# A fifth head slot for the experts' weights, and each head taken one place further forward

## The chip, the cores and the metric

The kernel runs on one core of a Trainium2 chip. The metric is the device time of one execution in microseconds. Before the change the median of three runs is 1368.46 us (1368.01 to 1369.26).

## The reference

Two residual layers work on a tensor `x` of 256 positions by 1024 channels, in fp32. Each layer has a mixer and a channel mixer, each followed by a layer norm. In layer 0 the channel mixer is a dense SwiGLU of width 2816, in layer 1 a mixture of 8 experts of width 3584:

```
logits = x @ router_w                       # 256 x 8
top_w  = softmax(top_k(logits, 2))          # two experts per position
ye     = (silu(x @ w_gate[e]) * (x @ w_up[e])) @ w_down[e]
out   += comb[:, e] * ye                    # e = 0..7
x      = layer_norm(ALPHA * x + out)
```

## The kernel before, in words

**Units.** All large weights lie in memory as units of 128 x 2048 fp32 (1 MB). There are 391 of them; 336 belong to the experts (8 experts of 14 chunks of 256 hidden columns, 3 units a chunk: two of gate and up, one of down). SyncE fetches them in order into eight `stage` slots. The fetch of unit k is queued behind a wait for `unit_used >= k - 7`: TensorE must have finished unit k - 8 (`fetch_expert`, L454).

**Heads and rests.** A product in nearly full fp32 is made of matmuls in fp32r on a rounded part (head) and a remainder (rest). ScalarE copies `stage` to `head` in fp32r (L590), VectorE subtracts head from stage into `rest` (L960), and TensorE then multiplies head and rest with the data's own head and rest. `rest` has eight slots over the same memory as `stage`. `head` has four slots, slot k % 4, so that the head of unit k waits for `unit_used >= k - 3`, which is unit k - 4.

**Experts.** Each expert's positions are gathered into at most 128 columns (`xg_head`, `xg_rest`). Odd experts are light: 64 positions suffice, the rest of the data lies in the upper half of `xg_head`, and a chunk takes 8 matmuls a unit. Even experts are heavy: 12 matmuls a unit (L1571 to L1573). The chunks are worked in an order written out by hand: 8 heavy ones, then light and heavy in turn, then 8 light ones. A second pass (`again`) exists for positions that find no place; the 391 unit fetches of the profile are those of one pass alone.

**Order in one chunk c.** TensorE turns the hidden values of chunk c (`turn_hidden`, L1833 heavy, L1824 light, after a wait for `hid_ready`), multiplies the two gate and up units of chunk c + 1, sometimes does a little of gathering or scattering, and multiplies the down unit of chunk c, with `fold` (L1817) between its halves where chunk c + 1 is light. ScalarE takes one head, then the head of the turned hidden values (L657, L813), then two heads, then the Silu of chunk c + 1 (L634; in light chunks a copy of the lower half, L650, and after the fold the Silu, L652). VectorE takes one rest, the rest of the turned values (L1020, L1390), two rests, then the product `hid` (L1002, L1015). Each engine works its own program strictly in order. The units that ScalarE names are `3c + 4`, then `3c + 5` and `3c + 6`; VectorE names the same.

Of the kernel before, what the change touches and what calls it, by code (L numbers as in the profile page):

```python
# [19 lines left out]
F32 = mybir.dt.float32  # L20
F32R = mybir.dt.float32r
I32 = mybir.dt.int32
U32 = mybir.dt.uint32
ALU = mybir.AluOpType
ACT = mybir.ActivationFunctionType
AX = mybir.AxisListType

P = 128
# [4 lines left out]
KD = D // P  # L33
# [9 lines left out]
EXPERTS, D_EXPERT = 8, 3584  # L43
# [5 lines left out]
UNIT = 2048  # L49
STAGE_SLOTS, HEAD_SLOTS = 8, 4  # L50
# [4 lines left out]
DENSE_UNITS, EXPERT_UNITS = 3 * DENSE_CHUNKS, 3 * EXPERT_CHUNKS  # L55
UNIT_L1 = MIX_UNITS + DENSE_UNITS
UNIT_MOE = UNIT_L1 + MIX_UNITS
N_UNITS = UNIT_MOE + EXPERTS * EXPERT_UNITS
CAP = P
# [8 lines left out]
MOE_CHUNKS = EXPERTS * EXPERT_CHUNKS  # L68
# [58 lines left out]
def build(nc, t, out):  # L127
    with ExitStack() as ctx:
        def sem(name):
            return ctx.enter_context(nc.semaphore(name))  # L130
# [5 lines left out]
        place = {"at": 0}  # L136

        def sb(name, shape, dt=F32, at=None):
            size = 4
            for n in shape[1:]:  # L140
                size *= n
            size = (size + 31) // 32 * 32
            if at is None:
                if size >= 512:
                    place["at"] = (place["at"] + 511) // 512 * 512
                at = place["at"]
                place["at"] += size
            assert at + size <= arena_bytes, (name, at, size)
            return nc.alloc_sbuf_tensor_at(name, shape, dt, offset=ARENA0 + at)

        stage = sb("stage", [P, STAGE_SLOTS, UNIT])
        rest = sb("rest", [P, STAGE_SLOTS, UNIT], F32R, at=0)
        head = sb("head", [P, HEAD_SLOTS, UNIT], F32R)
# [46 lines left out]
        def order_tile(name, shape, dt=F32):  # L200

            made = sb(name, shape, dt, at=place["order"])
            place["order"] += 512
            return made

        count = order_tile("count", [P, EXPERTS])
        key = order_tile("key", [P, EXPERTS])
# [54 lines left out]
        xg_head = sb("xg_head", [P, 2, KD, 2 * CAP], F32R, at=(arena + 511) // 512 * 512)  # L262
        assert (arena + 511) // 512 * 512 + 2 * KD * 2 * CAP * 4 <= mix_only + 512
        xt_head = sb("xt_head", [P, TT, D], F32R)
        xt_rest = sb("xt_rest", [P, TT, D], F32R)
        xg_rest = sb("xg_rest", [P, 2, KD, 2 * CAP], F32R)
        sel = sb("sel", [P, TT, 2 * CAP], F32R)
        selT = sb("selT", [P, 2, SEQ], F32R)
        xg_sum = sb("xg_sum", [P, KD, 2 * CAP], at=xT_rest_at)
# [9 lines left out]
        head_ready, rest_ready, unit_used = sem("head_ready"), sem("rest_ready"), sem("unit_used")  # L279
# [73 lines left out]
        def half_of(s):  # L353

            return 0 if s < 2 else (s - 1) % 2
# [52 lines left out]
        def expert_done(again, e):  # L408

            k0 = UNIT_MOE + again * EXPERTS * EXPERT_UNITS  # L410
            return k0 + min(3 * END[e] + 5, EXPERTS * EXPERT_UNITS)

        def down_bank(e):

            return 2 + 2 * (e % 2)
# [5 lines left out]
        def light(again, c):  # L421

            return not again and ORDER[c][0] in LIGHT
# [160 lines left out]
        def _(act):  # L584
            def split(k):

                act.wait_ge(landed[k % STAGE_SLOTS], (k // STAGE_SLOTS + 1) * 16)
                if k >= HEAD_SLOTS:
                    act.wait_ge(unit_used, k - HEAD_SLOTS + 1)
                act.activation(head[:, k % HEAD_SLOTS, :], stage[:, k % STAGE_SLOTS, :], ACT.Copy  # L590
                               ).then_inc(head_ready, 1)

            def xT_heads(k, l, name):
# [37 lines left out]
            def silu(used, banks):  # L631

                act.wait_ge(unit_used, used)
                act.activation(act_sb[:, 0:banks, :], ps[:, 0:banks, 0:FC], ACT.Silu).then_inc(act_ready, 1)  # L634
# [182 lines left out]
            def xg_gain(again, s, k):  # L817

                act.wait_ge(xg_ps, piece_of(again, s, k) + 1)
                act.activation(xg_sum[:, k, piece_cols(s)], gathered(again, s, k), ACT.Identity,  # L820
                               scale=vec(1, "ln1_g", k), bias=vec(1, "ln1_b", k)).then_inc(xg_gained_act, 1)
# [14 lines left out]
            def experts(again):  # L836
                k0 = UNIT_MOE + again * EXPERTS * EXPERT_UNITS
                g0 = CHUNK_MOE + again * MOE_CHUNKS
                if again:
                    split(k0)  # L840
                    split(k0 + 1)
                if again:
                    for k in range(KD):
                        xg_gain(again, 0, k)
                        xg_heads(again, 0, k)
                else:
                    xg_gain(again, 0, 0)
                    for k in range(0, KD, 2):
                        if k + 2 < KD:
                            xg_gain(again, 0, k + 2)  # L850
                        xg_heads(again, 0, k)
                        xg_heads(again, 0, k + 1)
                split(k0 + 2)
                split(k0 + 3)
                silu(k0 + 2, 1)
                for c in range(MOE_CHUNKS):
                    if c < MOE_CHUNKS - 1:
                        split(k0 + 3 * c + 4)
                    if light(again, c):
                        hT_light_heads(g0 + c)  # L860
                    else:
                        hT_heads(g0 + c, 1, 1)
                    if c - 1 in TURN_SEL:
                        take_selT(again, TURN_SEL[c - 1])
                    for s, k in GATHER.get(c - 1, ()):
                        xg_gain(again, s, k)
                        xg_heads(again, s, k)
                    if c - 1 in END:
                        ye_heads(again, END.index(c - 1))
                    if c < MOE_CHUNKS - 1:  # L870
                        split(k0 + 3 * c + 5)
                    if c < MOE_CHUNKS - 2:
                        split(k0 + 3 * c + 6)
                    if c < MOE_CHUNKS - 1:
                        if light(again, c + 1):
                            silu_light(chunk_gated(k0, c + 1), c + 1)
                        else:
                            silu(chunk_gated(k0, c + 1), 1)
                    if c == FLAG_AT and not again:
                        act.wait_ge(flag_ready, 1)  # L880
                        more = act.value_load(flag[0:1, 0:1], min_val=0, max_val=1)
                return None if again else more
# [39 lines left out]
            for n in range(2 * TT):  # L922
                i, cols = n // 2, slice(n % 2 * 512, n % 2 * 512 + 512)
# [24 lines left out]
        def _(dve):  # L948
# [8 lines left out]
            def split(k):  # L957

                dve.wait_ge(head_ready, k + 1)
                dve.tensor_tensor(rest[:, k % STAGE_SLOTS, :], stage[:, k % STAGE_SLOTS, :],  # L960
                                  head[:, k % HEAD_SLOTS, :].bitcast(F32), ALU.subtract).then_inc(rest_ready, 1)

            def xT_rests(k, l, name):

# [435 lines left out]
            def xg_rests(again, s, k):  # L1400

                dve.wait_ge(xg_h, piece_of(again, s, k) + 1)
                if gained_by_dve(again, s, k):
                    dve.wait_ge(xg_gained, k // 2 + 1)
                for p in SETS[s]:
                    a = p % 2
                    whole = slice(a * CAP, (a + 1) * CAP)
                    upper_cols = slice(a * CAP + HALF_CAP, (a + 1) * CAP)
                    lower_cols = slice(a * CAP, a * CAP + HALF_CAP)
                    if p in LIGHT and not again:  # L1410
                        last = dve.tensor_tensor(xg_head[:, half_of(s), k, upper_cols], xg_sum[:, k, lower_cols],
                                                 xg_head[:, half_of(s), k, lower_cols].bitcast(F32), ALU.subtract)
                    else:
                        last = dve.tensor_tensor(xg_rest[:, half_of(s), k, whole], xg_sum[:, k, whole],
                                                 xg_head[:, half_of(s), k, whole].bitcast(F32), ALU.subtract)
                last.then_inc(xg_ready, 1)

# [105 lines left out]
            for half in range(2):  # L1523
                k = slice(half * 4, half * 4 + 4)
# [43 lines left out]
        def _(pe):  # L1568
# [8 lines left out]

            def unit(k):

                return head[:, k % HEAD_SLOTS, :], rest[:, k % STAGE_SLOTS, :]  # L1580

            def to_channels(n):

# [446 lines left out]
            def experts(again):  # L2030


                k0 = UNIT_MOE + again * EXPERTS * EXPERT_UNITS
# [18 lines left out]
                def x_of(c):  # L2052

                    e = ORDER[c][0]
                    half, a = e // 2 % 2, e % 2
                    return (xg_head[:, half, :, :], xg_rest[:, half, :, :], [slice(a * CAP, (a + 1) * CAP)])

                def first_ready(c):
                    pe.wait_ge(xg_ready, piece_of(again, 0, c) + 1)
# [6 lines left out]
                for c in range(MOE_CHUNKS):  # L2066
                    e, j = ORDER[c]
                    last = c == MOE_CHUNKS - 1
# [138 lines left out]
```

## Time and profile before

| what | us |
|---|---|
| median of three runs | 1368.46 |
| the profiled execution's own time | 1367.28 |
| its span, first to last instruction | 1365.4 |
| TensorE matmuls busy | 1284.3 (94%) |
| VectorE busy | 1146.5 (84%) |
| ScalarE busy | 979.2 (72%) |
| fetches of 1024 KB units, median from issue to landing | 7.1 |

The experts' loop is the stretch from about 415 us to the end; the page's digits show TensorE and the DMA engines in their highest tenth through most of it, with the granted clock in its highest tenth too. A busy share counts the records of matmuls, which overlap: a matmul's record of 0.39 us stands at a pitch of 0.23 us. So a busy TensorE of 95% can hide time between matmuls, which is read from their start times.

### The profile page before, as it was taken

The numbers are of one execution on the slowest core, as the hardware profiler recorded it, in microseconds if no ns is written. First come the engines' busy times: TensorE is split into PE (matmuls) and PEld (weight loads), VectorE is DVE, ScalarE is ACT, GpSimd is POOL, SyncE is SP. The second block draws the span as 40 slices with busy tenths as digits, with TensorE's granted clock in tenths as the row PEclk, the third lists the DMA queues.
The fourth block names the chain that finished last, engine by engine and source line by source line (L and its number), as shares of the span: only waits on it lengthen the run. The fifth ranks groups of instructions, "written<-read, shape, count | busy, mean of one in ns | idle before, by whom it ended". The sixth has DMA issues, their size and how long they took to land.

```text
span 1365.4 us, 16254 instructions
## 1 busy us (share of the span) xinstructions
PE 1284.3 (94%) x6018; PEld 976.0 (71%) x6018; DVE 1146.5 (84%) x1076; ACT 979.2 (72%) x1020; POOL 66.5 (5%) x49
## 2 busy tenths in 40 slices
PE   9999999999988989899999999999999999999995
PEld 7977888879866867666666676666767666677653
DVE  6786644468879898899999989999998999999986
ACT  5756333356857777887888788788778878877874
POOL 2000500005001010000000000000000000000000
PEclk8998999989999999999999999999999999999998
DMA  9634655545328899999999999999999999999991
GB/s 355 258 139 139 222 186 185 185 154 185 107 79 314 318 382 368 351 369 381 398 392 385 373 353 349 376 405 392 379 382 357 346 378 407 399 374 384 402 381 64
DMA packets 59766, 421.79 MB, mean 309 GB/s; under 512 B 6897, under 2 KB 7057, under 8 KB 9505
## 3 DMA queue, kind: packets, MB, share of 16 engines
q1 hardware_dynamic: 57440, 413.16, 78.6%
q0 software_dynamic: 1856, 7.37, 1.6%
q8 instruction: 51, 0.84, 0.2%
q14 instruction: 35, 0.28, 0.1%
q10 hardware_dynamic: 384, 0.13, 0.0%
HBM read 418.02 MB, written 2.62 MB: 308 GB/s over the span
## 4 chain that ended last, share of the span: by engine, by line
PE 53%; DVE 32%; ACT 11%; issue 5%; POOL 0%; DVEq 0%; ACTq 0%; POOLq 0%
DVE rest L960 25%; PE ps L1571 12%; PE ps L1573 12%; PE ps L1572 12%; ACT head L590 9%; PE ps L1808 4%; PE ps L1810 3%; PE ps L1833 1%; PE ps L1824 1%; DVE hid L1002 1%; DVE hid L1015 1%; PE ps L1664 1%; DVE ye_rest L1423 1%; PE ps L1817 1%; PE ps L1863 1%
## 5 line engine op out<-in xcount | busy, mean ns | idle before, releaser
L960 DVE TENSOR_TENSOR rest<-stage,head 128x2048 fp32r<-128x2048 f32 x391 | 902.2, 2330 | 98.6 <-ACT head L590 96.9
L590 ACT ACTIVATE head<-stage 128x2048 fp32r<-128x2048 f32 x391 | 738.3, 1909 | 46.1 <-PE ps L1573 39.8
L1571 PE MATMUL ps<-head,xg_head 128*128 128x512 f32 x448 | 181.1, 404 | 0.0
L1808 PE MATMUL ps<-head,xg_head 128*128 128x512 f32 x448 | 180.9, 404 | 0.0
L1810 PE MATMUL ps<-rest,xg_head 128*64 128x512 f32 x448 | 175.8, 392 | 0.0
L1573 PE MATMUL ps<-head,xg_rest 128*128 128x512 f32 x448 | 175.1, 391 | 0.0
L1572 PE MATMUL ps<-rest,xg_head 128*128 128x512 f32 x448 | 174.8, 390 | 0.0
L1571 PE MATMUL ps<-head,hT_head 128*128 128x512 f32 x312 | 127.7, 409 | 0.0
L1573 PE MATMUL ps<-head,hT_rest 128*128 128x512 f32 x312 | 122.1, 391 | 0.0
L1572 PE MATMUL ps<-rest,hT_head 128*128 128x512 f32 x312 | 121.9, 391 | 0.0
L1808 PEld LDWEIGHTS ps<-head,xg_head 128*128 128x128 f32 x448 | 84.3, 188 | 38.3
L657 ACT ACTIVATE hT_head<-ps 128x256 fp32r<-128x256 f32 (+1 forms) x67 | 28.1, 419 | 114.8 <-PE ps L1833 114.8
L1571 PE MATMUL ps<-head,xT_head 128*128 128x512 f32 x240 | 96.2, 401 | 1.6 <-DVE xT_rest L1141 1.0
L1571 PEld LDWEIGHTS ps<-head,xg_head 128*128 128x128 f32 x448 | 84.1, 188 | 18.9
L1573 PEld LDWEIGHTS ps<-head,xg_rest 128*128 128x128 f32 x448 | 84.1, 188 | 18.5
L1572 PEld LDWEIGHTS ps<-rest,xg_head 128*128 128x128 f32 x448 | 84.3, 188 | 15.9
L1572 PE MATMUL ps<-rest,xT_head 128*128 128x512 f32 x240 | 94.7, 394 | 0.0
L1573 PE MATMUL ps<-head,xT_rest 128*128 128x512 f32 x240 | 94.6, 394 | 0.0
L1863 PE MATMUL ps<-head,hT_head 128*128 128x512 f32 x224 | 89.0, 397 | 0.7 <-DVE hT_head L1390 0.7
L1865 PE MATMUL ps<-rest,hT_head 128*64 128x512 f32 x224 | 88.7, 396 | 0.0
L1571 PEld LDWEIGHTS ps<-head,hT_head 128*128 128x128 f32 x312 | 58.6, 188 | 23.6 <-issue 12.0
L634 ACT ACTIVATE act_sb<-ps 128x256 f32<-128x256 f32 (+1 forms) x66 | 27.4, 416 | 65.1 <-PE ps L1573 65.0
(268 smaller groups left out, 1658.5 us busy)
## 6 DMA issues: line engine op xcount, KB each, us to landing
stage<-units SPq DMA_DIRECT2D x391, 1024.0 KB, 7.1
ln_rows<-ln_g POOLq DMA_DIRECT2D x4, 512.0 KB, 4.8
ln_rows<-ln_b POOLq DMA_DIRECT2D x4, 512.0 KB, 8.4
rel_bias_by_distance<-rb_rows POOLq DMA_DIRECT2D x1, 1536.0 KB, 10.8
xT_in<-x_channels SPq DMA_DIRECT2D x2, 512.0 KB, 6.6
xa<-x SPq DMA_DIRECT2D x1, 1024.0 KB, 20.7
bias<-rel_bias_by_distance POOLq DMA_DIRECT2D x1, 1024.0 KB, 11.6
out<-xa SPq DMA_DIRECT2D x4, 256.0 KB, 2.0
```

Source lines behind the costliest of these rows:

```text
L590: act.activation(head[:, k % HEAD_SLOTS, :], stage[:, k % STAGE_SLOTS, :], ACT.Copy).then_inc(head_ready, 1)
L634: act.activation(act_sb[:, 0:banks, :], ps[:, 0:banks, 0:FC], ACT.Silu).then_inc(act_ready, 1)
L657: act.activation(turned_head(g)[:, :, 0:banks * P], ps[:, bank, :].rearrange("p (k s) -> p k s", k=2)[:, :, 0:banks * P], ACT.Copy).then_i ...
L960: dve.tensor_tensor(rest[:, k % STAGE_SLOTS, :], stage[:, k % STAGE_SLOTS, :], head[:, k % HEAD_SLOTS, :].bitcast(F32), ALU.subtract).then ...
L1002: dve.tensor_tensor(hid[:, 0:banks, :], act_sb[:, 0:banks, :], ps[:, 0:banks, FC:2 * FC], ALU.mult).then_inc(hid_ready, 1)
L1571: pe.matmul(dst, lhs_head, rhs_head, start=start, stop=False, skip_group_check=True)
L1572: pe.matmul(dst, lhs_head, rhs_rest, start=False, stop=False, skip_group_check=True)
L1573: return pe.matmul(dst, lhs_rest, rhs_head, start=False, stop=stop, skip_group_check=True)
L1808: pe.matmul(ps[:, 0, :], x[:, n, a * CAP:(a + 1) * CAP], wh, start=(n == 0), stop=False, skip_group_check=True)
L1810: last = pe.matmul(ps[0:HALF_CAP, 0, :], x[:, n, a * CAP:a * CAP + HALF_CAP], wr, start=False, stop=False, skip_group_check=True)
L1863: pe.matmul(ps[:, bank + h, :], turned_light(g)[:, f, :], wh, start=(start and f == 0), stop=False, skip_group_check=True)
L1865: last = pe.matmul(ps[0:HALF_CAP, bank + h, :], turned_light(g)[:, f, 0:HALF_CAP], wr, start=False, stop=(stop and f == 1), skip_group_che ...
```

## The change

A fifth slot, `head5`, holds heads in the experts' first pass. `slots_of[k]` names the slot of unit k, the one used longest ago; `used_by[k]` is the unit that had it before. From the fifth unit of the experts on there are five slots, so that the head of unit k waits for unit k - 5. In the experts' loop ScalarE names `3c + 5` where it named `3c + 4`, and `3c + 6`, `3c + 7` where it named `3c + 5`, `3c + 6`; ahead of the loop it takes three heads in front of the first Silu, not two. VectorE's and SyncE's orders stay as they were. `xg_rest` is cut in two by the expert's parity; the odd half, `xg_rest2`, is written in the second pass alone and shares its memory with `head5`.

```diff
-        xg_rest = sb("xg_rest", [P, 2, KD, 2 * CAP], F32R)
+        xg_rest = sb("xg_rest", [P, 2, KD, CAP], F32R)
+        xg_rest2 = sb("xg_rest2", [P, 2, KD, CAP], F32R, at=place["at"])
+        head5 = sb("head5", [P, UNIT], F32R)
...
+        slots_of, last_user, used_by = [], {i: i - HEAD_SLOTS - 1 for i in range(HEAD_SLOTS + 1)}, []
+        for k in range(N_UNITS + EXPERTS * EXPERT_UNITS):
+            extra = UNIT_MOE + HEAD_SLOTS <= k < N_UNITS
+            slot = min(range(HEAD_SLOTS + extra), key=lambda i: last_user[i])
+            slots_of.append(slot)
+            used_by.append(last_user[slot])
+            last_user[slot] = k
+
+        def head_of(k):
+            return head5[:, :] if slots_of[k] == HEAD_SLOTS else head[:, slots_of[k], :]
...
                 act.wait_ge(landed[k % STAGE_SLOTS], (k // STAGE_SLOTS + 1) * 16)
-                if k >= HEAD_SLOTS:
-                    act.wait_ge(unit_used, k - HEAD_SLOTS + 1)
-                act.activation(head[:, k % HEAD_SLOTS, :], stage[:, k % STAGE_SLOTS, :], ACT.Copy
+                if used_by[k] >= 0:
+                    act.wait_ge(unit_used, used_by[k] + 1)
+                act.activation(head_of(k), stage[:, k % STAGE_SLOTS, :], ACT.Copy
                                ).then_inc(head_ready, 1)
...
                 split(k0 + 2)
                 split(k0 + 3)
+                split(k0 + 4)
                 silu(k0 + 2, 1)
                 for c in range(MOE_CHUNKS):
                     if c < MOE_CHUNKS - 1:
-                        split(k0 + 3 * c + 4)
+                        split(k0 + 3 * c + 5)
...
-                    if c < MOE_CHUNKS - 1:
-                        split(k0 + 3 * c + 5)
                     if c < MOE_CHUNKS - 2:
                         split(k0 + 3 * c + 6)
+                        split(k0 + 3 * c + 7)
                     if c < MOE_CHUNKS - 1:
...
-                        last = dve.tensor_tensor(xg_rest[:, half_of(s), k, whole], xg_sum[:, k, whole],
+                        dst = (xg_rest, xg_rest2)[a]
+                        last = dve.tensor_tensor(dst[:, half_of(s), k, :], xg_sum[:, k, whole],
...
-                    return (xg_head[:, half, :, :], xg_rest[:, half, :, :], [slice(a * CAP, (a + 1) * CAP)])
+                    return (xg_head[:, half, :, a * CAP:(a + 1) * CAP], (xg_rest, xg_rest2)[a][:, half, :, :],
+                            [slice(0, CAP)])
```

VectorE's `split` and TensorE's `unit` read `head_of(k)` in place of `head[:, k % HEAD_SLOTS, :]`.

## Rows read from the trace of the kernel before

**Rows 1.** The page: busy shares of the engines, and DMA in 40 slices.

```profile
PE 1284.3 (94%) x6018; PEld 976.0 (71%) x6018; DVE 1146.5 (84%) x1076; ACT 979.2 (72%) x1020; POOL 66.5 (5%) x49
...
DMA  9634655545328899999999999999999999999991
```

**Rows 2.** The page: the chain that ended last, by line.

```profile
DVE rest L960 25%; PE ps L1571 12%; PE ps L1573 12%; PE ps L1572 12%; ACT head L590 9%; PE ps L1808 4%; PE ps L1810 3%; PE ps L1833 1%; PE ps L1824 1%; DVE hid L1002 1%; DVE hid L1015 1%; PE ps L1664 1%; DVE ye_rest L1423 1%; PE ps L1817 1%; PE ps L1863 1%
```

**Rows 3.** Waits from 440 to 1330 us: total us, times, longest.

```profile
DVE rest L960 <- ACT head L590: 67.8, 116, 1.6
...
ACT head L590 <- PE ps L1573: 34.3, 40, 1.0
...
PE ps L1833 <- DVE hid L1002: 22.0, 40, 2.0
...
PE ps L1824 <- DVE hid L1015: 14.5, 36, 1.5
```

**Rows 4.** Timeline of VectorE, one pair of chunks: start us, us, what [idle before].

```profile
902.35 2.29 DVE L960 TENSOR_TENSOR rest<-stage,head 128x2048 fp32r<-128x2048 f32 x1 [0.30 <-ACT head L590]
904.56 0.42 DVE L1020 TENSOR_TENSOR hT_rest<-ps,hT_head 128x256 fp32r<-128x256 f32 x1
904.89 4.48 DVE L960 TENSOR_TENSOR rest<-stage,head 128x2048 fp32r<-128x2048 f32 x2
909.30 0.40 DVE L1015 TENSOR_TENSOR hid<-act_sb,ps 64x256 f32<-64x256 f32 x1
910.28 2.29 DVE L960 TENSOR_TENSOR rest<-stage,head 128x2048 fp32r<-128x2048 f32 x1 [0.59 <-ACT head L590]
...
912.69 4.72 DVE L960 TENSOR_TENSOR rest<-stage,head 128x2048 fp32r<-128x2048 f32 x2
917.33 0.41 DVE L1002 TENSOR_TENSOR hid<-act_sb,ps 128x256 f32<-128x256 f32 x1
```

**Rows 5.** Timeline of TensorE: the same pair, and a turn without a wait.

```profile
773.23 0.40 PE L1573 MATMUL ps<-head,hT_rest 128*128 128x512 f32 x1
773.56 0.34 PE L1824 MATMUL ps<-ident,hid 64*128 64x64 f32 x2
...
902.19 0.41 PE L1833 MATMUL ps<-ident,hid 128*128 128x128 f32 x2 [0.25 <-DVE hid L1002]
...
908.97 0.39 PE L1572 MATMUL ps<-rest,hT_head 128*128 128x512 f32 x1
909.20 0.39 PE L1573 MATMUL ps<-head,hT_rest 128*128 128x512 f32 x1
909.84 0.31 PE L1824 MATMUL ps<-ident,hid 64*128 64x64 f32 x2 [0.25 <-DVE hid L1015]
...
917.89 0.41 PE L1833 MATMUL ps<-ident,hid 128*128 128x128 f32 x2 [0.25 <-DVE hid L1002]
```

**Rows 6.** DMA share and rate in two stretches (the last two columns).

```profile
640.00:715.00 75.00, 72.61 (x310) 51.81 (x308) 69.84 (x48) 61.08 (x54) 0.00 (x0) 1.00 1.00 398
765.00:840.00 75.00, 68.48 (x313) 50.25 (x314) 66.28 (x67) 61.82 (x67) 0.00 (x0) 1.00 0.94 358
```

**Rows 7.** A unit's fetch, issued by SyncE, and the landings from 880 to 950 us.

```profile
897.55 0.33 SPq L459 DMA_DIRECT2D stage<-units  x1
...
DMA to landing us min/median/max: 6.5/7.6/9.7
```

**Rows 8.** Timeline of ScalarE in the same pair.

```profile
902.92 3.72 ACT L590 ACTIVATE head<-stage 128x2048 fp32r<-128x2048 f32 x2
906.66 0.60 ACT L650 ACTIVATE lower_half<-ps 64x512 fp32r<-64x512 f32 x1
...
908.35 1.90 ACT L590 ACTIVATE head<-stage 128x2048 fp32r<-128x2048 f32 x1
```

**Rows 9.** The first Silu of the experts, and the product behind it.

```profile
411.98 0.38 ACT L634 ACTIVATE act_sb<-ps 128x256 f32<-128x256 f32 x1 [0.42 <-PE ps L1573]
...
414.35 0.42 DVE L1002 TENSOR_TENSOR hid<-act_sb,ps 128x256 f32<-128x256 f32 x1
```

More of the change, by code:

```diff
@@ L960, in split @@
                 dve.tensor_tensor(rest[:, k % STAGE_SLOTS, :], stage[:, k % STAGE_SLOTS, :],
-                                  head[:, k % HEAD_SLOTS, :].bitcast(F32), ALU.subtract).then_inc(rest_ready, 1)
+                                  head_of(k).bitcast(F32), ALU.subtract).then_inc(rest_ready, 1)
             def xT_rests(k, l, name):
@@ L1578, in unit @@
             def unit(k):
-                return head[:, k % HEAD_SLOTS, :], rest[:, k % STAGE_SLOTS, :]
+                return head_of(k), rest[:, k % STAGE_SLOTS, :]
             def to_channels(n):
```

## The prediction, made before the result was known

> **What bounds the kernel now.** I read the busy shares first, then the chain of waits, the table of waits, the timelines of one pair of chunks engine by engine, and last the DMA. The shares show TensorE at 94% and the DMA engines in their highest tenth from about 480 us on [rows 1]: two resources near their end, and the experts' loop, two thirds of the span, is where both are. The chain says what joins them: a quarter of it is VectorE making rests and 9% ScalarE making heads [rows 2]. So TensorE is not alone on the path. The table of waits gives the order of cause: VectorE waits 67.8 us in 116 places for a head, and TensorE waits 22.0 + 14.5 = 36.5 us in 76 places for `hid`, the product that VectorE makes behind its rests [rows 3].
>
> One pair, heavy and light, shows how. VectorE gets its first head 0.30 us late at 902.35, works a rest, the turned values and two rests without a gap, and only then comes to `hid` at 909.30 [rows 4]. TensorE's last matmul before the turn started at 909.20 and the turn at 909.84 [rows 5]. The next half is alike: rest at 910.28 after 0.59 us of waiting, `hid` at 917.33, turn at 917.89 [rows 4, 5]. A late head thus delays three rests, these delay `hid`, and `hid` delays TensorE. The cycle lasts 917.89 - 902.19 = 15.70 us. It holds six units of 1.049 MB, 401 GB/s.
>
> **The wait that goes.** Each head is taken one unit earlier in ScalarE's program. With five slots the head of unit k waits for unit k - 5, and standing one place forward it waits for the same unit at the same place as its predecessor did. No new wait for TensorE arises: the 34.3 us that ScalarE waits there [rows 3] stay and only change their unit. What VectorE wants has been made one head ago, so the 67.8 us should nearly vanish. Instructions neither come nor go: 391 heads and 391 rests before and after.
>
> Is VectorE then quick enough? From start to start a rest takes 2.21 us, the turned values 0.33, two rests 4.41, in the second half rest and turned values 2.41 and two rests 4.41 again [rows 4]; with 0.33 for each `hid`, as for the turned values, the pair needs 2.21 + 0.33 + 4.41 + 0.33 + 2.41 + 4.41 + 0.33 = 14.43 us. TensorE's own need: matmuls stand 0.23 us apart (908.97, 909.20), and a turn without a wait starts 0.33 after the last matmul, 0.10 more than a pitch [rows 5]. At 909.20 to 909.84 it is 0.64, of which 0.31 is avoidable; the other turn, with the same 0.25 us of recorded wait, counts the same. So TensorE needs 15.70 - 0.62 = 15.08 us, and VectorE with 14.43 is no longer behind it.
>
> Over the loop: 36.5 us of recorded wait; a matmul's record overlaps the next by 0.39 - 0.23 = 0.16 us, so the true gap is larger by 76 x 0.16 = 12.2; of it 76 x 0.10 = 7.6 stays. 36.5 + 12.2 - 7.6 = **41 us** can go. That is the upper bound of this part; its lower bound is 0, if something else turns out to be late at the same places. I take it whole, since the pair's sum leaves VectorE 0.6 us to spare, and look for the next thing late.
>
> **What is late next: the transfers.** A head taken earlier needs its unit landed earlier, and the fetch does not move: it still waits for unit k - 8. Take the tightest place, ScalarE's second head before the copy of the lower half. That copy stands at 906.66, the two heads ahead of it start at 902.92, so the second starts at 902.92 + 3.72 - 1.90 = 904.74 [rows 8]. The unit that will stand there after the change now has its head at 908.35 [rows 8] and was issued at 897.55 [rows 7]. It has 10.8 us today and will have 904.74 - 897.55 = 7.2 us. Landings around it take 6.5 to 9.7 us, in the median 7.6 [rows 7]. So this head will wait 0.4 us in the median pair even at the old pace; at 0.62 us a pair less, half of it between issue and head, 0.7 us. Behind it in order stand the copy of the lower half, the fold and TensorE, which has almost nothing spare there. In such pairs the gain of 0.62 would be used up nearly whole.
>
> The rate says the same. A pair in 15.08 us wants 6 x 1.049 / 15.08 = 417 GB/s. In the stretch from 640 to 715 us the DMA engines are busy all the time and move 398 GB/s; from 765 to 840, with gathers among the chunks, they are busy 94% and move 358 [rows 6]. Three more stretches are like the first, 204 us together, so 279 / 15.7 = 18 pairs are plain. These have 18 x 0.62 = 11 us of the 41, and I let them keep 3 (bounds: none, if 398 is the ceiling; 11, if a fuller queue moves 417). The other 30 us lie where there is room in the rate, 358 against 398 being 10%, but where transfers also come in bursts and the same tight head stands in each pair; I let them keep 60%, 18 us (bounds 5 and 30). Sum of what stays: 3 + 18 = **21 us**.
>
> A DMA page's rule bears on this. The stretch at full share moved 398 GB/s [rows 6]. The Trainium skill (SBUF — State Buffer, "Summary: rules for kernel authors") says to reckon transfers from HBM into SBUF at about 358 GB/s, bound by the HBM; by that rule the experts' fetches would already be at their end and the gain 0. The trace moves more than that for 75 us, so the rule does not hold for this core, and the chance I give "no change" does not come from it. The Trainium skill (HBM Reference, "Specifications (TRN2)") puts a core that streams alone at about 425 GB/s; by that a pair's 6.29 MB would take an estimated 14.8 us, less than TensorE's 15.08, and the whole 41 us would stay. The 398 speaks against it, and the case is the first rival below.
>
> **Edits that cost nothing.** The third head ahead of the first Silu pushes that Silu from 411.98 by at most 1.90 us, to end by 414.26; its reader, `hid`, starts at 414.35 because VectorE is busy with rests until then [rows 9]. Without that cover it would cost up to 1.9 us once. Halving `xg_rest` moves addresses only: its even half is written and read as before, by the same instructions. The extra `head5` is read as any other slot. SyncE's issues are neither moved nor changed; they come sooner only as TensorE does.
>
> **Result of the sum.** The profiled execution took 1367.28 us; 1367.28 - 21 = 1346.3. The median of the runs is 1.2 above it, so 1347.5. I say **1347 us**.
>
> **Rivals.**
> 1. *The whole 41 us stays.* The queue of fetches moves more when it is fuller, the tight head finds its unit, and TensorE is the bound: 1368.5 - 41 = 1327. For it: the DMA share is 94% in the gather stretches. Against it: 398 GB/s at a share of 1.00 [rows 6], with 417 wanted in plain pairs.
> 2. *No change.* The DMA share is in its highest tenth from 480 us on; if 398 GB/s is an end for all, and gather stretches run at 358 because of slow transfers and not for want of requests, every microsecond VectorE wins is waited for at the landing. 1365 to 1371. Against it: the waits before heads in the table are TensorE's, not the DMA's [rows 3]. It is also how it would look if late heads were not what makes `hid` late.
> 3. *Slower.* ScalarE, in order, now stands before the Silu and the copy of the lower half waiting for a landing, where before only a later unit would have been late. Place: the second head before L650, once a pair, 52 pairs. Price: each microsecond of wait there is a microsecond of TensorE. It decides against the change when the wait exceeds 41 / 52 = 0.79 us a pair on average, that is landings of 7.2 - 0.3 + 0.8 = 7.7 us at this place over the whole loop; the median of the plain stretch is 7.6 [rows 7], near it, but landings are quicker where TensorE is slower. At 8.0 us in the mean it would be 52 x 0.3 = 16 us over, 1384.
>
> **Chances.** Forecast 0.63 (its own range 1336 to 1360), the whole gain 0.14, no change 0.14, slower 0.09. Range for 8 in 10: 1328 to 1366; it leaves out the slower case and most of no change. A measurement of this kernel tells about 0.2% (2.7 us) from nothing. Faster by more: 0.63 + 0.14 and a little of the third case, 0.79; within: 0.12; slower: 0.09.
>
> **What the profile after would show.** VectorE's wait for heads in the loop falls from 67.8 us to under 15; if it stays, the first step is wrong. TensorE's waits for `hid` fall from 36.5 to under 12. New rows appear: ScalarE's heads waiting for the fetches, 10 to 30 us in total, mostly before L650, and TensorE's wait for the fold grows. The rate in the loop rises by about 2.5%, with the share of the plain stretches at 1.00 and their pairs at 15.4 to 15.6 us; pairs with gathers lose most. The prediction is wrong if plain pairs reach 15.1 us (rival 1), if waits for fetches pass 40 us (rivals 2 and 3), or if TensorE's waits for `hid` vanish and the time stands.

## The result, and the profile after

The changed kernel takes 1323.35 us in the median of four runs (1322.85 to 1327.34), the kernel before 1368.24: a ratio of 0.9677, 95% interval 0.9658 to 0.9697. It is 44.9 us faster. The forecast was 1347, with 1328 as the lower end: the sign was right, the size was not. What came is the first rival, the whole 41 us, and 4 more.

The page of the changed kernel: span, busy shares, DMA and rate in 40 slices, the chain by line.

```profile
span 1321.1 us, 16253 instructions
...
PE 1270.2 (96%) x6018; PEld 975.6 (74%) x6018; DVE 1142.5 (86%) x1076; ACT 977.1 (74%) x1020; POOL 66.6 (5%) x49
...
DMA  9633655544335899999999999999999999999992
GB/s 354 280 128 127 206 216 188 183 178 154 111 143 184 328 360 416 371 382 405 409 403 401 401 387 367 390 415 413 395 393 378 380 403 421 411 391 399 416 396 88
...
PE ps L1586 17%; PE ps L1588 16%; PE ps L1587 16%; PE ps L1823 6%; PE ps L1825 6%; ACT head L604 5%; DVE rest L974 4%; DMA stage<-units 4%; PE ps L1878 3%; PE ps L1880 3%; PE ps L1832 2%; PE ps L1961 1%; PE ps L1848 1%; PE ps L1839 1%; DMA rel_bias_by_distance<-rb_rows 1%
```

The instruction counts are those of before [rows 1]; nothing was saved in work. The chain changed its owner: VectorE's rests held 25% of it [rows 2], now 4%, and TensorE's matmuls stand in their place. Fetches appear in it with 4%: they were not there before.

The changed kernel's waits from 440 to 1290 us (us in total, times, longest; lines moved by 14 or 15: L604 is the head, L664 the copy of the lower half, L1832 the fold, L1848 the heavy turn):

```profile
ACT head L604 <- PE ps L1588: 26.8, 39, 0.7
...
DVE hid L1029 <- ACT act_sb L666: 19.7, 42, 1.3
...
PE ps L1832 <- ACT lower_half L664: 11.5, 14, 1.4
...
ACT head L604 <- DMA stage<-units: 5.6, 16, 0.5
...
PE ps L1848 <- DVE hid L1016: 2.3, 2, 1.9
```

VectorE's wait for heads, 67.8 us in [rows 3], has no row any more. TensorE's waits for `hid` are 2.3 us, not 36.5. VectorE now waits for the Silu, that is, it is early. Heads wait 5.6 us for fetches.

One pair, as in [rows 4, 5, 8]. TensorE of the changed kernel:

```profile
864.03 0.38 PE L1848 MATMUL ps<-ident,hid 128*128 128x128 f32 x2
...
869.42 0.45 PE L1832 MATMUL ps<-lower_half,ident_r 64*64 64x512 f32 x1
...
871.05 0.39 PE L1588 MATMUL ps<-head,hT_rest 128*128 128x512 f32 x1
871.37 0.33 PE L1839 MATMUL ps<-ident,hid 64*128 64x64 f32 x2
...
878.85 0.39 PE L1880 MATMUL ps<-rest,hT_head 128*64 128x512 f32 x1
879.08 0.38 PE L1848 MATMUL ps<-ident,hid 128*128 128x128 f32 x2
```

The pair lasts 879.08 - 864.03 = 15.05 us; 15.08 had been worked out for a TensorE that waits for nothing. The turns stand 0.32 and 0.23 us behind the last matmul, where one was 0.64. ScalarE in the next pair shows the tight place:

```profile
879.52 0.38 ACT L671 ACTIVATE hT_head<-ps 128x256 fp32r<-128x256 f32 x1
879.78 1.92 ACT L604 ACTIVATE head<-stage 128x2048 fp32r<-128x2048 f32 x1
882.10 1.92 ACT L604 ACTIVATE head<-stage 128x2048 fp32r<-128x2048 f32 x1 [0.39 <-DMA stage<-units]
884.04 0.60 ACT L664 ACTIVATE lower_half<-ps 64x512 fp32r<-64x512 f32 x1
```

The chain that ended last, in order of time, has the fetch that this head waits for, from its issue to its landing:

```profile
874.85 7.22 DMA stage<-units
```

The head waits 0.39 us for a landing that took 7.22: the wait that the prediction had named, at its place. But heads wait for a fetch in 16 places of the loop, not in each of the 52 pairs that the prediction counted, and the longest wait is 0.5 us.

### The profile page after: what moved, and what is told of

It is laid out like the page before. It is cut to its first block, busy times and chain, and to the rows that moved or that the text cites. A ratio compares the mean times of both kernels' runs of the same rounds, so it can differ in the third digit from the quotient of the medians.

```text
span 1321.1 us, 16253 instructions
## 1 busy us (share of the span) xinstructions
PE 1270.2 (96%) x6018; PEld 975.6 (74%) x6018; DVE 1142.5 (86%) x1076; ACT 977.1 (74%) x1020; POOL 66.6 (5%) x49
## 4 chain that ended last, share of the span: by engine, by line
PE 77%; DVE 8%; ACT 7%; DMA 6%; issue 2%; POOL 0%; SPq 0%; ACTq 0%; DVEq 0%
PE ps L1586 17%; PE ps L1588 16%; PE ps L1587 16%; PE ps L1823 6%; PE ps L1825 6%; ACT head L604 5%; DVE rest L974 4%; DMA stage<-units 4%; PE ps L1878 3%; PE ps L1880 3%; PE ps L1832 2%; PE ps L1961 1%; PE ps L1848 1%; PE ps L1839 1%; DMA rel_bias_by_distance<-rb_rows 1%
## 5 line engine op out<-in xcount | busy, mean ns | idle before, releaser
L604 ACT ACTIVATE head<-stage 128x2048 fp32r<-128x2048 f32 x391 | 741.0, 1912 | 49.6 <-PE ps L1588 32.0
```

The lines of the kernel that those rows point to most:

```text
L604: act.activation(head_of(k), stage[:, k % STAGE_SLOTS, :], ACT.Copy).then_inc(head_ready, 1)
```

## Experiments

**The slot alone.** ScalarE's order of before, five slots:

```diff
-                split(k0 + 4)
...
-                        split(k0 + 3 * c + 5)
+                        split(k0 + 3 * c + 4)
...
-                        split(k0 + 3 * c + 6)
-                        split(k0 + 3 * c + 7)
+                        split(k0 + 3 * c + 5)
+                        split(k0 + 3 * c + 6)
```

> The changed kernel with ScalarE's order of before: five head slots, but each head stands where it stood. Theory 1 (what counted was the head behind the Silu, late in ScalarE's order; VectorE waited for it 0.30 and 0.59 us in the pair of rows 4): the slot alone lets the third head start up to 0.9 us sooner, where VectorE was hardly waiting, so the time stays at 1360 to 1368 us and VectorE's waits for heads stay above 50 us. Rival (what counted was ScalarE's 34.3 us of waiting for a free slot): at least half of the gain is there, under 1346 us, and VectorE's waits for heads are halved.

1365.54 us, ratio 0.9981 (0.9970 to 0.9992): 2 to 3 us of the 45, as the first theory expected. The table of waits from 440 to 1330 us:

```profile
DVE rest L974 <- ACT head L604: 69.0, 99, 1.6
```

ScalarE no longer waits for a slot (the table has no such row), yet VectorE waits as long as before, and TensorE waits 38.5 us for `hid` where it waited 36.5. The timeline of ScalarE says where the won time went:

```profile
896.61 1.90 ACT L604 ACTIVATE head<-stage 128x2048 fp32r<-128x2048 f32 x1
900.33 0.39 ACT L648 ACTIVATE act_sb<-ps 128x256 f32<-128x256 f32 x1 [1.82 <-PE ps L1588]
900.61 1.91 ACT L604 ACTIVATE head<-stage 128x2048 fp32r<-128x2048 f32 x1
```

It is idle for 1.82 us in front of the Silu, and the head that VectorE wants still stands behind it.

**The order alone.** The forward heads in four slots (`extra = False`).

> The changed kernel with four head slots as before: each head one place further forward, but it waits for unit k - 4. Theory 1: the last head in front of each Silu now waits for the same matmul as the Silu, so each Silu starts a head (1.9 us) later, of which TensorE's down unit hides 0.4 to 0.9 us; 1.0 to 1.5 us over 112 chunks, against 45 won: 1430 to 1490 us. Rival (the order alone makes the gain, the slot is not needed): 1323 to 1335 us.

1433.32 us, 1.0474 (1.0451 to 1.0496). From 440 to 1290 us:

```profile
ACT head L604 <- PE ps L1588: 145.0, 135, 2.5
```

Without the slot, the last head before each Silu waits for the matmul that the Silu waits for. The order alone costs 66 us and the slot alone brings 2 to 3: the slot makes the idle time, the order uses it.

**A stage slot less, before and after.** `STAGE_SLOTS` 7 in place of 8.

> The kernel before with seven stage and rest slots instead of eight, so that each fetch is issued one unit later, about 2.6 us. Theory 1 (before the change no head was near its landing: 10.8 us from issue to head in rows 7 and 8 against landings of 7.6): 8.2 us still suffice nearly everywhere, time within 5 us of 1368, ScalarE's waits for fetches under 10 us in total. Rival (the transfers were already at their end, 398 GB/s at full share): over 10 us slower and ScalarE waits for fetches over 30 us.

> The changed kernel with seven stage and rest slots instead of eight: each fetch is issued one unit later. The head in front of the lower half's copy then has some 4.5 us instead of 7 and no landing was under 4.6. Theory 1 (the changed kernel lives just inside the landings): ScalarE waits 1 to 2.5 us a pair for fetches, TensorE waits behind it, 50 to 120 us slower than the changed kernel, 1373 to 1445 us, slower than the kernel before with seven. Rival (a head that waits for its landing is mostly hidden by the down units): under 15 us slower than the changed kernel, 1323 to 1338.

The kernel before with seven: 1369.17 us, 1.0012 (1.0000 to 1.0025), heads waiting for fetches 2.5 us in all. The changed kernel with seven: 1408.98 us in the median of only two executions, which lie 15 us apart, 1.0296 (1.0230 to 1.0362). That is 87 us slower than the 1322.43 us of the changed kernel when it ran again. In both cases the first theory was right. The waits over the whole loop, 440 to 1400 us:

```profile
ACT head L604 <- DMA stage<-units: 101.7, 137, 2.4
PE ps L1832 <- ACT lower_half L664: 79.3, 49, 3.1
```

In the changed kernel with eight slots the same two rows, from 440 us to the end of its loop, are 5.6 and 12.0 us. So heads wait 96 us longer for their landings and TensorE 67 us longer for the copy. The profiled execution took 1416.45 us, 94 more than the 1322.85 with eight slots. The other 27 us are in the busy time of TensorE, for nearly as many matmuls (the loop with seven slots, then with eight; the columns are length, busy time of TensorE, its weight loads, VectorE, ScalarE and GpSimd, granted clock, DMA share, GB/s):

```profile
440.00:1400.00 960.00, 875.37 (x3742) 633.62 (x3742) 832.25 (x667) 736.39 (x681) 8.42 (x5) 0.97 0.92 351
440.00:1303.00 863.00, 847.93 (x3732) 619.10 (x3732) 827.16 (x666) 724.84 (x679) 8.43 (x5) 1.00 0.98 389
```

The granted clock is 0.97 in the one and 1.00 in the other: where TensorE waits more often, stretches at the lower of its two levels (1.2 and 2.4 GHz) come in between. In sum the late landings of this run cost about their own length in time, as the slower rival had it, but in two ways: about seven tenths as waits of TensorE, three tenths as matmuls at the lower clock. What was wrong was how late the landings are with eight slots. Before the change no gain from the eighth slot can be told from noise; after it, the kernel without it is slower than the kernel before.

**What the queues can move.** The changed kernel without one of its three products in the heavy chunks of the experts (`lean[0]` is set ahead of them).

```diff
+                if lean[0]:
+                    return pe.matmul(dst, lhs_rest, rhs_head, start=False, stop=stop, skip_group_check=True)
                 pe.matmul(dst, lhs_head, rhs_rest, start=False, stop=False, skip_group_check=True)
```

> The changed kernel without one of the three products (weights' head by the data's rest) in the heavy chunks of the experts, so its output lacks that term. TensorE's need for a plain pair falls from 15.08 by 12 matmuls of 0.227 us to 12.4 us, VectorE's stays at 14.43; something other than TensorE must set the pace. Theory 1 (398 GB/s was what the kernel asked for, not what the queues can move): the rate in the loop rises over 410 GB/s, plain pairs take 14.5 to 15.0 us, the whole 1290 to 1312 us. Rival (a ceiling near 400 GB/s): the rate stays at 399 to 402 GB/s, heads wait for fetches, and the time is within 5 us of the changed kernel, 1318 to 1328.

The expectation names the product wrongly. In `three` the left side is the data and the right side the weights, so what the edit leaves out is the weights' rest by the data's head: its trace has matmuls on `head,xg_head` and on `head,xg_rest` in the heavy chunks, and none on `rest,xg_head`. The number of matmuls left out is the one expected, and TensorE still waits for every rest, so the argument stands.

1299.72 us, 0.9498 (0.9481 to 0.9515), 22.7 us below the changed kernel. One plain pair of it (a pair without gathers or scatters; columns as above), 75 us of its loop, and 660 us of it:

```profile
640.90:655.30 14.40, 12.61 (x53) 8.63 (x54) 14.40 (x11) 12.71 (x12) 0.00 (x0) 1.00 1.01 427
...
1150.00:1225.00 75.00, 65.63 (x283) 45.51 (x283) 75.00 (x58) 65.43 (x58) 0.00 (x0) 1.00 1.01 427
...
600.00:1260.00 660.00, 579.89 (x2432) 401.78 (x2431) 649.45 (x512) 571.97 (x525) 0.00 (x0) 0.97 1.00 410
```

The pair takes 14.40 us, a little below the 14.5 expected and what the prediction had worked out for VectorE (14.43), and VectorE is busy for all of it. The queues bring 427 GB/s, over one pair and over 75 us. So 398 was not their end. Six units in 14.40 us would be 437 GB/s; in this kernel heads wait 15.3 us for fetches from 440 to 1290 us, so that 427 may be near the end, which was not tested.

**The other way to the same time.** In the kernel before, VectorE makes `hid` in front of the last of its two rests. ScalarE and the slots are untouched.

```diff
-                    if c < MOE_CHUNKS - 2:
-                        split(k0 + 3 * c + 6)
                     if c < MOE_CHUNKS - 1:
                         if light(again, c + 1):
                             hidden_light(g0 + c + 1)
                         else:
                             hidden(g0 + c + 1, 1)
+                    if c < MOE_CHUNKS - 2:
+                        split(k0 + 3 * c + 6)
```

> The kernel before, with one edit on VectorE alone: the product hid of chunk c + 1 stands in front of the last of the two rests and not behind it. ScalarE's order and the four head slots are those of before. Theory 1 (a late head costs time only because hid stands behind three rests): TensorE's 36.5 us of waits for hid fall to under 12, VectorE's waits for heads stay near 65, and the time is 1323 to 1340 us; the second gate unit's rest comes 0.3 to 0.7 us nearer to its use. Rival (the fifth slot and the forward heads are needed, since VectorE as a whole is paced by late heads): 1355 to 1368 us, with TensorE waiting for rests instead.

1327.24 us, 0.9694 (0.9679 to 0.9708): nearly the whole gain with four slots. Its waits, 440 to 1330 us:

```profile
DVE rest L960 <- ACT head L590: 4.7, 7, 1.6
...
PE ps L1833 <- DVE hid L1002: 0.5, 1, 0.5
```

TensorE's waits for `hid` fell as expected. VectorE's waits for heads were expected to stay near 65 us and fell to 4.7: a rest moved behind `hid` covers the time in which the head behind the Silu is made. So the late head was a cost only together with three rests in front of `hid`; either can be moved. The expectation for the rival, 1355 us or more, was clearly missed: the fifth slot is one way to the gain, not a condition for it.

**Further on.** In ten light chunks where ScalarE has a gather or an expert's result as well, the second head goes behind the copy of the lower half:

```diff
+LATE = (15, 17, 35, 45, 47, 63, 73, 75, 91, 103)
...
                 act.activation(lower_half[:, :], ps[HALF_CAP:P, 0, :], ACT.Copy).then_inc(lower_taken, 1)
+                if between is not None:
+                    split(between)
```

> The changed kernel once more, as the measure for the next one on the same chip: 1322 to 1328 us.

> The changed kernel, where in ten light chunks (those in which ScalarE also gathers or takes an expert's result) the second head in front of the lower half's copy is taken behind that copy. Theory 1 (TensorE is the bound but for these folds, which wait 0.2 to 1.5 us each for the lower half, 12.5 us in all): 3 to 10 us faster than the changed kernel, 1313 to 1320 us. Rival (the transfers set the pace now, at 399 GB/s and a share of 0.99): no change, 1321 to 1327 us.

> The changed kernel with the second head behind the lower half's copy in all light chunks from the tenth on to the last of the alternating ones, not in ten only. Theory 1 (in plain chunks the copy is on time by 0.3 us, so that moving the head only makes the Silu behind it late): slower than with ten, 1320 to 1335 us. Rival (the head that waits for its landing in front of the copy costs 0.2 us and more in each pair): as fast or faster than with ten, 1310 to 1319 us.

The changed kernel once more 1322.43 us (1320.48 to 1325.05), with the ten chunks 1318.78 (1318.02 to 1320.17; 0.9642 of before, 0.9629 to 0.9655). With all light chunks up to the 104th 1320.82 (0.9651, 0.9638 to 0.9664). That is 2.0 us more than with ten, but the intervals overlap: the run does not show a difference, and it decides for neither theory. With ten, TensorE's wait for the copy falls (440 to 1290 us):

```profile
PE ps L1837 <- ACT lower_half L665: 3.5, 5, 1.7
```

The changed kernel had 11.5 us there; 8.0 us of wait less bought 3.7 us. This is the fastest version that ran and leaves nothing out.

Last, both edits together, `hid` in front of the last rest and the ten chunks:

> The changed kernel with both edits: hid in front of the last of the two rests on VectorE, and in ten light chunks the second head behind the lower half's copy. Theory 1 (after the change hid no longer waits behind rests: TensorE waits 2.3 us for it over the loop): the sooner hid adds nothing to the 1318.8 us of the ten chunks alone, 1316 to 1321 us. Rival (each of the two ways to get hid sooner covers chunks that the other misses, such as the first ones, where TensorE still waits up to 1.9 us): 1309 to 1315 us.

1324.22 us, 0.9680 (0.9667 to 0.9693): both expectations missed, it is 5.4 us slower than the ten chunks alone. VectorE and TensorE in a heavy chunk with a scatter, whose next chunk is light:

```profile
593.27 0.41 DVE L1021 TENSOR_TENSOR hid<-act_sb,ps 128x256 f32<-128x256 f32 x1
593.60 4.48 DVE L979 TENSOR_TENSOR rest<-stage,head 128x2048 fp32r<-128x2048 f32 x2
598.01 0.41 DVE L1039 TENSOR_TENSOR hT_rest<-ps,hT_head 128x256 fp32r<-128x256 f32 x1
...
598.11 0.40 PE L1993 MATMUL ps<-ye_rest,selT 128*128 128x512 f32 x1
598.67 0.47 PE L1591 MATMUL ps<-head,hT_head 128*128 128x512 f32 x1 [0.17 <-issue]
```

The rest moved behind `hid` puts two rests in front of the turned values' own rest, which ends at 598.42. The down matmul that needs it comes 0.56 us after its predecessor, not 0.23. That this accounts for all 5.4 us was not tested. Some of it is something else: in the two profiled executions 1.6 us of the difference are there by the second turn of the loop, where the granted clock from 405 to 440 us was 0.95 in this one and 1.00 with the ten chunks alone.

## Why the prediction was right or wrong

*The late head, VectorE's three rests, `hid`, the turn:* right in direction. The wait for heads went (forecast under 15 us, measured no row), the waits for `hid` went (under 12, measured 2.3), the pair shown came to 15.05 us for 15.08. That the slot and the order are needed together was argued in the prediction and is now shown from both sides. The reading of late heads as the cause was too narrow: `hid` placed sooner does the same. One reading of [rows 4] is wrong: the last two rests there take 917.33 - 912.69 = 4.64 us, not 4.41, so the rows give 14.66 for VectorE. As its need the 14.43 holds all the same, as the lean kernel's 14.40 shows.

*The 41 us:* right in size; as an upper bound a little low. From the first turn to the last the loop took 1346.28 - 415.02 = 931.3 us and takes 1303.02 - 414.17 = 888.9; 42.4 us less. The other 2.0 us of the profiled 44.4 (1367.28 to 1322.85 in own time) lie outside it, 0.9 before the first turn and the rest behind the last; they were not looked into.

*The edits that cost nothing:* right. The first turn comes at 414.17, not later than the 415.02 of before.

*What is late next:* this step failed, in both of its terms. It let 3 of 11 us stay in the plain pairs and 18 of 30 elsewhere, 21 in all; 42 stayed. Taken from turn to turn in the two traces, the 18 pairs that took under 16.0 us before gave 10.4 us, nearly all of their 11. The rest of the loop gave the other 32.0. Nine of the 18 pairs now take 15.01 to 15.06 us, eight 15.25 to 15.48, one 16.17.

The first reason for it was a ceiling of 398 GB/s, read from a stretch whose DMA share was 1.00 [rows 6]. That share says that engines have packets, not that they could move no more: the pairs there took 15.7 us and asked for 401 GB/s, no head waited for a fetch, and 398 was the answer to that. The trace of before had the higher figure, in the very pair that the prediction worked out to 401. The kernel before, the same columns as above:

```profile
902.19:917.89 15.70, 15.20 (x65) 10.90 (x66) 14.66 (x10) 12.92 (x12) 0.00 (x0) 1.00 1.01 424
```

And five plain pairs of the kernel after in a row, which ask for 414:

```profile
848.73:924.67 75.94, 75.61 (x329) 55.00 (x328) 73.24 (x52) 64.29 (x57) 0.00 (x0) 1.00 1.01 413
```

They get what they ask for. The experiment with less matmul work shows 427 over 75 us. The Trainium skill (HBM Reference, "Specifications (TRN2)") puts a core that streams alone at about 425 GB/s. The 427 agrees with it; the prediction set 398 against it as a measurement, but the 398 measured the kernel's demand.

The second reason was the tight head: 0.7 us of wait in each plain pair, one to one, and the same place in every other pair. Heads wait 5.6 us in all, and TensorE's wait for the fold grew only from 9.1 to 11.5 us. Three things made it too large. First, the pair of [rows 4, 5, 7, 8] is among the tightest. Between the issue of the fetch and the start that its head was to get lay 7.2 us there. In the median of the 48 pairs of a light and a heavy chunk it was 7.8, and in the six where ScalarE also rounds gathered values 10.1 to 10.4. Second, the landing of 7.6 us is the median of all units of the stretch [rows 7]; the unit that stands at this place landed in 7.0 us in the median of the 48, before and after the change. Read pair by pair in the trace of before, the landing exceeds that room in 9 of the 48, by 2.5 us in all at the old pace: the trace on hand did not bear out the term. Third, it gave no credit to the fold's own slack. In the pair without a wait ScalarE's copy is done at 868.48 + 0.60 = 869.08 and the fold starts at 869.42, so that 0.3 us are to spare before TensorE notices:

```profile
868.48 0.60 ACT L664 ACTIVATE lower_half<-ps 64x512 fp32r<-64x512 f32 x1
```

*The rivals:* the first was the outcome and had 0.14. Against it stood one number, the 398. The slower case had its place and, in sum, its price right. Its condition, a wait of over 0.79 us a pair, is met with seven stage slots (101.7 us over the loop, about 2 us a pair), because each fetch is issued later, and not with eight (5.6 us, 0.1 a pair).

## What to carry to other kernels

A full DMA share with the kernel's own pace as its rate is no ceiling: divide the bytes of a cycle by its time, and if that is the rate read, the queues only followed. Look for the highest rate over a single cycle instead. Before a wait worked out for one place is multiplied by its occurrences, read room and landing at all of them: the pair at hand may be the extreme one. When an in-order engine feeds the bound one late, list what stands in front of the one instruction that the bound engine waits for: moving that instruction ahead in its own queue (here `hid`, with no memory at all) can give nearly what a buffer and a new order elsewhere give. And test such edits one at a time: `hid` moved forward on top of the fastest version made it 5.4 us slower.

## What the runs showed of the hardware that was not expected

With the 16 DMA engines at a share of 1.00 or 1.01, the same fetches of 1 MB moved 398, 410, 413, 424 and 427 GB/s in different stretches and kernels. The landing hardly tells the kernels apart: 7.1 us in the median before and 7.2 after, while the rate rose from 376 (440 to 1330 us) to 394 (440 to 1290 us). How much of the loop's average below 427 is want of requests and how much slow transfers was not separated; in the lean kernel, whose heads wait for fetches in 41 places, the average over 660 us was still 410.

The granted clock made a late landing dearer than the wait of TensorE that it causes. With seven stage slots TensorE waited 67 us more, and its matmuls took 27 us more at a granted clock of 0.97 against 1.00. Nor did the same wait always lead to the same clock: behind 3.02 us of waiting at the first turn, the next matmuls of the kernel with both edits stood 0.43 us apart (413.25, 413.68, 414.11), and behind 3.08 us at the same place those of the changed kernel 0.23 (414.65, 414.88, 415.11).
